# Attention of a two-layer decoder step: weight loads issued one group earlier, K-row transposes moved into the score loop, one pass fewer in the denominator

## What was changed

The weight loads become a function, which is called for the next group at the top of the current one. The K-row transposes leave their place after V and become a generator with PS[0] as its only bank; the score loop advances it in every second turn and empties it at the end. In the denominator the clamp to 1e-18 is merged into the instruction before it: into the copy in layer 0, into the addition of the sink in layer 1.

```diff
--- before.py
+++ after.py
@@ -395,6 +395,26 @@
             def wview(c0, ncols=128):
                 return w_in.h[:, c0:c0 + ncols].rearrange("(k p) c -> p k c", p=128)
 
+            its = [(hp_, g_) for hp_ in range(8) for g_ in groups]
+
+            def issue_w(idx):
+                hp_, g_ = its[idx]
+                wb_ = wT[idx % 2]
+                if isA:
+                    cq = g_ * 3072 + hp_ * 128
+                    S.dma("pool", wb_[0].h[:], wview(cq), writes=[wb_[0]])
+                    S.dma("pool", wb_[1].h[:], wview(cq + 1024), writes=[wb_[1]])
+                    S.dma("pool", wb_[2].h[:], wview(cq + 2048), writes=[wb_[2]])
+                else:
+                    S.dma("pool", wb_[0].h[:], wview(hp_ * 128), writes=[wb_[0]])
+                    if hp_ % 4 == 0:
+                        kvh_ = hp_ // 4
+                        for hh in range(2):
+                            S.dma("pool", wb_[1].h[:, :, hh * 64:(hh + 1) * 64], wview(1024 + kvh_ * 64, 64), pwrites=[wb_[1]])
+                            S.dma("pool", wb_[2].h[:, :, hh * 64:(hh + 1) * 64], wview(1152 + kvh_ * 64, 64), pwrites=[wb_[2]])
+                        wb_[1].seal()
+                        wb_[2].seal()
+
             for hp in range(8):
                 for g in groups:
                     d = GD[g]
@@ -405,23 +425,11 @@
                     voff = [0, 18, 42][g] if isA else 90
                     do_kv = isA or (hp % 4 == 0)
                     wb = wT[cnt["w"] % 2]
+                    if cnt["w"] == 0:
+                        issue_w(0)
+                    if cnt["w"] + 1 < len(its):
+                        issue_w(cnt["w"] + 1)
                     cnt["w"] += 1
-                    if isA:
-                        cq = g * 3072 + hp * 128
-                        S.dma("pool", wb[0].h[:], wview(cq), writes=[wb[0]])
-                        S.dma("pool", wb[1].h[:], wview(cq + 1024), writes=[wb[1]])
-                        S.dma("pool", wb[2].h[:], wview(cq + 2048), writes=[wb[2]])
-                    else:
-                        S.dma("pool", wb[0].h[:], wview(hp * 128), writes=[wb[0]])
-                        if do_kv:
-                            kvh = hp // 4
-                            for hh in range(2):
-                                S.dma("pool", wb[1].h[:, :, hh * 64:(hh + 1) * 64], wview(1024 + kvh * 64, 64), pwrites=[wb[1]])
-                                S.dma("pool", wb[2].h[:, :, hh * 64:(hh + 1) * 64], wview(1152 + kvh * 64, 64), pwrites=[wb[2]])
-                            wb[1].seal()
-                            wb[2].seal()
-                        else:
-                            wkv = wT[0] if (cnt["w"] % 2 == 1) else wT[1]
                     stop_at('a%d_w' % layer)
                     gq = pvec.h[:, PV_GQA + g:PV_GQA + g + 1] if isA else pvec.h[:, PV_GQB:PV_GQB + 1]
                     gk = pvec.h[:, PV_GKA + g:PV_GKA + g + 1] if isA else pvec.h[:, PV_GKB:PV_GKB + 1]
@@ -553,21 +561,23 @@
                         Vt.seal()
                         stop_at('a%d_v' % layer)
 
-                        for j in range(d):
-                            bank = bq[rr["ps"] % 2]
-                            rr["ps"] += 1
-                            S.op("pe", lambda e, j=j, bank=bank: e.transpose(bank.h[:, 0:128], kTf.h[:, j * 128:(j + 1) * 128], ident),
-                                 reads=[kTf, cst], writes=[bank])
-                            vft = vf[cnt["vf"] % 4]
-                            cnt["vf"] += 1
-                            S.op("act", lambda e, vft=vft, bank=bank: e.activation(out=vft.h[:, :], in_=bank.h[:, 0:128], func=AF.Copy),
-                                 reads=[bank], writes=[vft])
-                            if isA:
-                                S.dma("sp", kvp[g].h[j * 128:(j + 1) * 128, hp * 128:(hp + 1) * 128], vft.h[:, :],
-                                      reads=[vft], pwrites=[kvp[g]], owner=vft)
-                            else:
-                                kvh = hp // 4
-                                S.dma("sp", bp.h[:, kvh * 64:(kvh + 1) * 64], vft.h[:, 0:64], reads=[vft], pwrites=[bp], owner=vft)
+                    def ktr_gen():
+                        if do_kv:
+                            for j in range(d):
+                                S.op("pe", lambda e, j=j: e.transpose(PS[0].h[:, 0:128], kTf.h[:, j * 128:(j + 1) * 128], ident),
+                                     reads=[kTf, cst], writes=[PS[0]])
+                                vft = vf[cnt["vf"] % 4]
+                                cnt["vf"] += 1
+                                S.op("act", lambda e, vft=vft: e.activation(out=vft.h[:, :], in_=PS[0].h[:, 0:128], func=AF.Copy),
+                                     reads=[PS[0]], writes=[vft])
+                                if isA:
+                                    S.dma("sp", kvp[g].h[j * 128:(j + 1) * 128, hp * 128:(hp + 1) * 128], vft.h[:, :],
+                                          reads=[vft], pwrites=[kvp[g]], owner=vft)
+                                else:
+                                    kvh = hp // 4
+                                    S.dma("sp", bp.h[:, kvh * 64:(kvh + 1) * 64], vft.h[:, 0:64], reads=[vft], pwrites=[bp], owner=vft)
+                                yield
+                        yield
 
                     stop_at('a%d_qkv' % layer)
                     gi = g if isA else 0
@@ -774,6 +784,7 @@
                         yield
 
                     dg = decode_gen()
+                    kg = ktr_gen()
                     PD = 2
                     for ui in range(len(units) + PD):
                         if ui < len(units):
@@ -782,7 +793,11 @@
                             unit_pv(ui - PD)
                         next(dg, None)
                         next(dg, None)
+                        if ui % 2 == 1:
+                            next(kg, None)
                     for _ in dg:
+                        pass
+                    for _ in kg:
                         pass
                     acc.seal()
 
@@ -791,11 +806,13 @@
                 tden = kTf
                 td = tden.h[0:64, nlo:NC]
                 for hh in range(2):
-                    S.op("dve", lambda e, hh=hh: e.tensor_copy(out=td, in_=acc.h[64:128, hh, nlo:NC]), reads=[acc], writes=[tden])
-                    if not isA:
+                    if isA:
+                        S.op("dve", lambda e, hh=hh: e.tensor_scalar(out=td, in0=acc.h[64:128, hh, nlo:NC], scalar1=1e-18, scalar2=None, op0=ALU.max),
+                             reads=[acc], writes=[tden])
+                    else:
+                        S.op("dve", lambda e, hh=hh: e.tensor_copy(out=td, in_=acc.h[64:128, hh, nlo:NC]), reads=[acc], writes=[tden])
                         S.op("dve", lambda e, hh=hh: e.tensor_scalar(out=td, in0=td, scalar1=esink.h[0:64, 2 * hp + hh:2 * hp + hh + 1],
-                                                                    scalar2=None, op0=ALU.add), reads=[tden, esink], writes=[tden])
-                    S.op("dve", lambda e: e.tensor_scalar(out=td, in0=td, scalar1=1e-18, scalar2=None, op0=ALU.max), reads=[tden], writes=[tden])
+                                                                    scalar2=1e-18, op0=ALU.add, op1=ALU.max), reads=[tden, esink], writes=[tden])
                     S.op("act", lambda e: e.activation(out=td, in_=td, func=AF.Ln), reads=[tden], writes=[tden])
                     S.op("act", lambda e: e.activation(out=td, in_=td, func=AF.Exp, scale=-1.0), reads=[tden], writes=[tden])
                     if hh == 0:
```

## The computation

```python
# layer 0: x += W_out_a . DilatedMix(RMSNorm(x));  x += SwiGLU(RMSNorm(x))
# layer 1: x += W_out_b . SinkSWA(RMSNorm(x));     x += Top2of8SwiGLU(RMSNorm(x))
A_GROUPS = ((128, 1), (512, 4), (2048, 16))        # window, dilation; 16 heads x 64 each
qkv = einsum('ntd,dc->ntc', h, w_in).reshape(N, T, 3, 3, 16, 64)
q = rms_norm(qkv[:, :, :, 0], q_gain); k = rms_norm(qkv[:, :, :, 1], k_gain); v = qkv[:, :, :, 2]
for g, (window, dil) in enumerate(A_GROUPS):
    o, l = dilated_group_prompt(q[:, :, g], k[:, :, g], v[:, :, g], dil, window // dil, slopes, None)
    new_a_p[g] = stack([k[:, S - window:, g], v[:, S - window:, g]])   # the last window of K and V rows is an output
    # the decode rows attend to their caches in the same way
x = x + out_proj(merge_by_denominator(outs, lses), w_out)
# layer 1: one group (window 128), 16 q heads on 2 kv heads, a learned sink in the denominator
```

## Where the time went without the edit

| | |
|---|---|
| time, median of 2 | 6506.47 us (6502.2 to 6510.74) |
| profiled execution | 6558.74 us, span 6557.2 us (slowest core; the others from 6490.9) |
| PE / PEld / DVE / ACT / POOL busy | 75% / 41% / 41% / 29% / 6% |
| chain that ended last | PE 62%, DVE 14%, ACT 12%, issue 8%, DMA 3% |

### Profiler output for the unedited kernel

One profiled execution on the slowest core, in us unless ns is written; L12 is line 12 of the kernel. 1 busy time (PEld: TensorE's weight loads), 2 busy tenths in 40 slices (PEclk: granted clock), 3 DMA queues, 4 the chain that ended last, 5 costly groups with the idle time before them and its releaser, 6 DMA issues.

```text
span 6557.2 us, 87995 instructions; the slowest of 8 cores (6490.9 to 6557.2 us)
## 1 busy us (share of the span) xinstructions
PE 4947.6 (75%) x30257; PEld 2703.4 (41%) x30257; DVE 2701.6 (41%) x4602; ACT 1923.3 (29%) x3779; POOL 422.2 (6%) x452
## 2 busy tenths in 40 slices
PE   4666667666666676767996554449999999999998
PEld 2344444444444444433443332234444444444444
DVE  2455555555555555432223556223233233232332
ACT  4434343434343434322012455121001011011011
POOL 0000000000000000000110000001111011011110
PEclk6676767676777676778998566659999999998988
DMA  3312121212121212132334110303333233333333
GB/s 111 32 29 27 28 28 28 28 29 28 28 28 28 28 28 28 24 99 26 34 34 83 14 17 12 97 7 34 33 38 37 29 34 37 31 35 32 38 30 69
DMA packets 630769, 239.88 MB, mean 37 GB/s; under 512 B 563088, under 2 KB 619152, under 8 KB 629696
## 3 DMA queue, kind: packets, MB, share of 16 engines
q0 software_dynamic: 553984, 140.01, 22.5%
q1 hardware_dynamic: 76352, 94.24, 4.6%
HBM read 325.46 MB, written 48.71 MB: 57 GB/s over the span
## 4 chain that ended last, share of the span: by engine, by line
PE 62%; DVE 14%; ACT 12%; issue 8%; DMA 3%; ACTq 0%; DVEq 0%; SPq 0%; POOL 0%; POOLq 0%
PE t_ps L951 25%; PE t_ps L979 12%; PE t_ps L519 6%; PE t_ps L442 6%; DVE a_qz_u L265 3%; ACT a_et_u L617 2%; ACT a_sd_u L257 2%; PE t_ps L839 2%; ACT a_sd_u L259 1%; DVE a_acc_u L652 1%; PE t_ps L609 1%; DVE a_qd_u L674 1%; PE t_ps L276 1%; PE t_ps L610 1%; ACT a_kTf_u L799 1%
## 5 line engine op out<-in xcount | busy, mean ns | idle before, releaser
L951 PE MATMUL t_ps<-f_h_u,f_wgu_u 128*128 128x512 bf16 (+2 forms) x8800 | 1637.7, 348 | 11.9 <-DMA f_wgu_u<-w_gu_dense 11.9
L951 PEld LDWEIGHTS t_ps<-f_h_u,f_wgu_u 128*128 128x128 bf16 x8800 | 760.8, 99 | 888.3 <-issue 176.6
L442 PE MATMUL t_ps<-t_R,a_w_u 128*128 128x512 bf16 (+1 forms) x2640 | 705.3, 427 | 314.1 <-DVE a_qz_u L265 246.6
L979 PE MATMUL t_ps<-f_a_u,f_wd_u 128*128 128x512 bf16 (+2 forms) x4400 | 821.6, 345 | 57.6 <-DVE t_R L982 42.0
L955 ACT ACTIVATE f_sg_u<-t_ps 128x512 f32<-128x512 f32 (+2 forms) x550 | 285.2, 519 | 1426.5 <-PE t_ps L951 1424.6
L957 DVE TENSOR_TENSOR f_sg_u<-f_sg_u,t_ps 128x512 f32<-128x512 f32 (+1 forms) x440 | 256.6, 583 | 847.2 <-PE t_ps L951 824.3
L979 PEld LDWEIGHTS t_ps<-f_a_u,f_wd_u 128*128 128x128 bf16 x4400 | 383.2, 99 | 496.0 <-issue 114.7
L442 PEld LDWEIGHTS t_ps<-t_R,a_w_u 128*128 128x128 bf16 x2640 | 275.6, 113 | 725.9 <-issue 580.7
L265 DVE SCALAR_TENSOR_TENSOR a_qz_u<-t_ps,t_pvec,a_sd_u 64x512 bf16<-64x512 f32 (+1 forms) x320 | 447.8, 1399 | 262.1 <-ACT a_sd_u L259 228.4
L982 DVE TENSOR_TENSOR t_R<-t_R,t_ps 128x512 f32<-128x512 f32 (+2 forms) x400 | 230.2, 589 | 640.6 <-PE t_ps L979 640.6
L617 ACT ACTIVATE a_et_u<-t_ps 128x512 bf16<-128x512 f32 x520 | 307.3, 596 | 520.0 <-PE t_ps L610 422.9
(11 more groups left out here) (143 smaller groups left out, 4845.1 us busy)
## 6 DMA issues: line engine op xcount, KB each, us to landing
f_wgu_u<-w_gu_moe POOLq DMA_DIRECT2D x176, 256.0 KB, 4.9
f_wd_u<-w_down_moe POOLq DMA_DIRECT2D x64, 352.0 KB, 5.4
a_w_u<-w_in_a POOLq DMA_DIRECT2D x72, 256.0 KB, 9.5
p_xr_u<-xin SPq DMA_DIRECT2D x33, 512.0 KB, 7.7
a_kc_u<-ca POOLq DMA_DIRECT2D x24, 512.0 KB, 8.1
a_vc_u<-ca POOLq DMA_DIRECT2D x24, 512.0 KB, 8.1
kvp<-a_vf_u SPq DMA_DIRECT2D x176, 64.0 KB, 1.6
f_wgu_u<-w_gu_dense POOLq DMA_DIRECT2D x44, 256.0 KB, 5.1
```

The source lines that it names most:

```text
L442: ins = e.matmul(bank.h[:, 0:n], lhsT=wt.h[:, k, :], rhs=hsrc[:, k, col0 + c0:col0 + c0 + n], start=(k == 0), stop=(k == KC - 1))
L951: i = e.matmul(bank.h[:, 0:n], lhsT=wb[which].h[:, k, :], rhs=hT.h[:, k, c0:c0 + n], start=(k == 0), stop=(k == KC - 1))
L979: i = e.matmul(py.h[:, 0:n], lhsT=wdt.h[:, j, :], rhs=aT.h[:, j, c0:c0 + n], start=(j == 0), stop=(j == 10))
```

## Forecast, written ahead of the run

Attention was taken as a chain of hand-offs between PE, ACT and DVE at reduced TensorE clock, no engine full. 6506 - 60 (transposes) - 40 (denominator), weight loads 0, gave about 6406 us; stated 6412, range 6355 to 6480.

## Measured

Change in run time: -1.7%.

The changed kernel takes 0.9827 of the time of the kernel before, 95% interval 0.9809 to 0.9844: 6506.5 us x 0.9827 = 6394 us, 112.6 us less. The forecast was 6412 us, range 6355 to 6480, and within 2%.

The account below looks back on a forecast made before the run.

Parts of the forecast that it names:

- What leaves with the transposes: K-row transposes between V and scores: 9.2 us in each of eight 16-fold groups, 2 us per 4-fold; 90 us leave.
- What comes back: Transposes in the score loop: of 71 us of PE work less than half shows, 30 us back; net -60 us.
- The denominator: Denominator at the end of head pairs: one DVE pass of 1.26 us fewer, 32 times, all on the path, -40 us.
- The weight loads: Weight prefetch on GpSimd's queue: holds only loads, already runs ahead; weights then sit ahead of kc and vc; 0 us.
- The other side: Score loop: in-order PE delays the next exponential 1.2 us per transpose, 204 us back, about 6580; over 2% slower: 0.03.

## Review

### Why the prediction held, point by point

**The main cause.** The gain of 112.6 us (ratio 0.9827) comes from two things that were serial and are so no longer. The 1, 4 or 16 transposes of the last K window, which stood alone between the V projection and the scores, now run inside the score loop: done alone, this took 68 us off. And one DVE pass of 1.26 us over the denominator is gone 32 times: done alone, 40 us. Both together, without the earlier weight loads, took 115.5 us off, and the whole change measured beside it 115.4.

**What leaves with the transposes.** The forecast took 9.2 us from each of the eight 16-fold groups and 2 us from each 4-fold one, 90 us in all. With the transposes moved alone, the V stages of layer 0 fell from 520 to 425 us on the two cores read closely, 94 us, and by 92 us on all eight: 9.5, 2.0 and 0.1 us for a group with sixteen, four and one. (The prediction's own rows, 1122.43 to 1131.13 and 0.65 us of wait, give 9.35 and not 9.2 us, 75 us and not 74.) The block took this long because its steps waited for each other: one transpose with its copy took 0.58 us (9.35 over 16), though the copy takes 0.28 us. In the kernel before ACT waits between the copies now for a transpose, now for the store that has to free an output buffer:

```profile
1124.63 0.66 ACT L563 ACTIVATE a_vf_u<-t_ps 128x128 f32<-128x128 f32 x2 [0.45 <-PE t_ps L559]
1125.77 0.28 ACT L563 ACTIVATE a_vf_u<-t_ps 128x128 f32<-128x128 f32 x1 [0.48 <-DMA kvp<-a_vf_u]
```

**What comes back.** The forecast said 30 us, less than half of the 71 us of PE work, with the argument that ACT waits 0.6 us before each large exponential. With the transposes moved alone, the score stages of layer 0 are 25 us longer (1123 against 1098 us on two cores; 25 us on all eight as well, once one wait is taken out: at the end of each decode step ACT's second small output copy waits until the store of the first has landed), and 94 less 25 is 69 us, where 68 were measured. So 25 us come back, 0.15 us per transpose. The size was nearly right, but it was a guess within a bound, and the reason was half right. ACT does have room for the copy; PE has none for the transpose. Late in the loop of a 16-fold group three pairs of units took 6.06 us before, with PE busy for 5.98 us at a granted clock of 0.50, and 6.36 us after, with PE busy throughout. With transposes, copies and stores left out of the changed kernel it took only about 9 us less. That looks like a smaller cost, but in that kernel's one trace ACT's wait for the decode stores was 63 us, against 46 and 43 us in the two traces with the transposes in place, and less this wait the score stages were 22 us shorter. Between these two figures, 9 and 22 us, the cost in the changed kernel stays open.

**The denominator.** Forecast -40 us, with the argument that the logarithm on ACT waits for just this pass and that the next head pair's squares, and PE behind them, stand in ACT's queue. Measured -40 us with this edit alone. The merged instruction takes 1.30 us, as long as the plain copy of the same shape that it replaces (1230 ns is the copy of layer 1, which is shorter), so the clamp costs nothing in it.

**The weight loads.** Forecast 0, because the queue held nothing but loads and already ran a group ahead. That holds: only the first projection of each layer waits for a weight load, and the projection stages took 899 us before and 896 us with this edit alone. The title of the change named it first, and it gains nothing: with and without it the kernel took 6380.3 and 6380.2 us. One part of the picture was wrong, that the weights stay together behind the same buffer release: they went out 14 to 60 us apart, and the two cache loads of 0.5 MB each, which had been some 7 us apart, together behind the third. Alone the edit took 11 us more, with 7 us more of ACT's wait for the small decode stores. In the trace of the whole change the cache loads land in 10.7 and 12.6 us instead of 8.1, and the longest landing of such a store is 6.2 us, against 4.6 before. The Trainium skill, page "DMA: Bandwidth & Descriptors", section "Queues, rings and completion order", says that each DMA engine takes turns between the queues that it has work for, so loads from one engine and stores from another share the same 16. The longer landings agree with this; that they are the cause of the 11 us was not shown.

**The other side.** The way to a slower kernel was a delay of 1.2 us per transpose in PE's order of work, 204 us back. The measured 25 us is 0.15 us per transpose.

**The size.** The sum was -100 us, that is 6406; the forecast named 6412 without a reason for the other 6. Measured were -112.6 us and 6394. Of the 12 us that the sum is short, 8 are in the net of the transposes (-68 against -60: 2 to 4 us more left than forecast, 5 us less came back). The other 4 are within the scatter of parts that the change doesn't touch (from the end of the first attention to the start of the second took 737 to 755 us in these traces).

### What to carry to other kernels

A block of small dependent steps that stands alone between two stages costs its chain: here 0.55 us for each transpose with its copy. Put one step of it in every second turn of a loop, with a bank that the loop doesn't use, and it costs only what the engines of the loop have no gap for, here 0.15 us, of PE. Look for that gap on every engine that the step uses, not only on the one that is seen waiting. Before moving a load forward, look at the issuing queue: one that holds only loads already runs ahead as far as its buffers allow, and moving a load there only changes what goes out beside it. To price a step that is hidden in a loop, leaving it out is not enough: compare the waits as well, as another one can be longer without it. One pass saved on the one chain that every engine queues behind was worth its full time here (40 us for 32 passes of 1.26 us), with DVE busy for only 41% of the span.

### What the runs showed of the hardware

- The same changed kernel, at the same granted clock (0.81), spends 1133 us in the score stages of layer 0 in one execution and 1106 us in another (cores 2 and 3), while the mean spans of its eighteen four-core halves near that clock agree within 0.5% (6375 to 6405 us). The difference is ACT's wait for 8 KB stores: 69.6 against 41.4 us. A stage difference of 2% between one execution of each of two kernels proves nothing; it misled one expectation here.
- At a granted clock of 0.50, a 128x128 f32 transpose put among bf16 matmuls is listed with 0.47 us, but the next matmul starts 0.27 us after it, and two units grow from 1.98 to 2.13 us.
- A clamp merged into a copy of 64x2192 f32 costs nothing (1.30 us with and without it), one of its own 1.29 us.
- Three weight loads of 256 KB issued together land in 8.0 to 11.2 us (medians of the four kernels with the old order), issued apart in 4.3 to 4.6 us. The second of the two 512 KB cache loads landed in 6.8 to 10.2 us with the old order, and in 10.3 to 13.7 us when issued right behind the first.
